# A two-layer hybrid encoder on one core: split output projection, HGRN levels in 32-key tiles, earlier first norm

## What was changed

The first norm's sums of squares move from ScalarE and GpSimd to VectorE. In the first feed-forward block of a layer ScalarE splits the fourth and fifth units (the third to fifth are `n0 + 2` to `n0 + 4`) ahead of the norm's scale and not behind it, and VectorE ahead of the first gating. The parameter work of S5 goes to later steps of that block (ScalarE at 1 and 3, VectorE at 2 and 4). The HGRN levels up to size 16 multiply blocks of 32 keys with the queries of the same block; sizes 32 and 64 multiply the needed keys alone and are copied into place. The output projection is split like the other weights, in 16 quarters (`OUT_PARTS`), and its three inputs too; the buffers of the next block are freed by those splits.

```diff
-IN_QUARTERS = QUARTERS * IN_UNITS
+IN_QUARTERS = QUARTERS * (IN_UNITS + OUT_UNITS)
+OUT_PARTS = [(0, 3), (1, 3), (0, 0), (1, 0), (3, 3), (3, 0), (2, 3), (2, 0),
+             (0, 1), (0, 2), (1, 1), (1, 2), (2, 1), (2, 2), (3, 1), (3, 2)]
...
+BLK = 32
+NBLK = P // BLK
+SMALL = [size for size in LEVELS if 2 * size <= BLK]
...
-                    sp.wait_ge(out_unit_done, l * OUT_UNITS + p + 1)
+                    sp.wait_ge(in_lo_written, l * IN_QUARTERS + IN_UNITS * QUARTERS + (10, 12, 14)[p])
                     load(l * UNITS + FFN_UNITS + IN_UNITS + OUT_UNITS + p, p)
...
-            sum_squares(0, first=True)
...
+                pool.memset(attn[:, :, :], 0.0).then_inc(attn_cleared, 1)
...
                     split_hi(n0 + 2, v0, 2)
+                else:
+                    split_hi(n0 + 3, v0 + 1, 0)
+                    split_hi(n0 + 4, v0 + 1, 1)
                 e.wait_ge(sums_done, norm + 1)
                 e.activation(ln_ms[:, :], bank(3)[:, 0:T], ACT.Ln, scale=1.0 / D, bias=eps[:, :]
                              ).then_inc(rstd_steps, 1)
                 e.wait_ge(rstd_steps, rstd_step)
                 e.activation(rstd[:, :], ln_ms[:, :], ACT.Exp, scale=-0.5).then_inc(rstd_ready, 1)
-                split_hi(n0 + 3, v0 + 1, 0)
-
-            def ffn_steps(f, n0, v0, ahead, between=lambda: None, later=lambda: None):
+                if norm:
...
+                for i in range(ITERS - 2):
+                    if i:
+                        gated(i, i % 2, first=i == 1)
+                    split_three(i, first=i == 0)
+                    if i in stages:
+                        stages[i]()
...
-            for m in range(KT):
-                square(0, m, first=True)
...
-                def parameters():
+                def step_sizes():
 
                     e.wait_ge(par_loaded, l * 16 + 16)
                     e.activation(rows[:, 7, :], prm("row_step"), ACT.Exp)
                     e.activation(s5s[:, 0, :], prm("log_step"), ACT.Exp).then_inc(s5_dt, 1)
-                    e.wait_ge(s5_args, l * 2 + 1)
+
+                def functions():
+
+                    e.wait_ge(s5_args, l * 2 + 2)
                     e.activation(mag[:, :], s5s[:, 1, :], ACT.Exp).then_inc(s5_funs, 1)
                     e.activation(lbs[:, 2:4, :], lbs[:, 0:2, :], ACT.Exp).then_inc(s5_funs, 1)
-                    e.wait_ge(s5_args, l * 2 + 2)
+                    e.wait_ge(row_args, l + 1)
+                    e.activation(rows[:, 0, :], rows[:, 0, :], ACT.Exp).then_inc(row_funs, 1)
                     e.activation(s5s[:, 4, :], s5s[:, 3, :], ACT.Sin).then_inc(s5_funs, 1)
                     e.activation(s5s[:, 5, :], s5s[:, 3, :], ACT.Sin, scale=0.5).then_inc(s5_funs, 1)
...
-                ffn_steps(l * 2, l * SPLIT_UNITS, l * VISITS, False, parameters, row_functions)
+                ffn_steps(l * 2, l * SPLIT_UNITS, l * VISITS, False, {1: step_sizes, 3: functions})
...
+                e.wait_ge(lev_read, l * NSTEP + len(SMALL) + 1)
+                e.wait_ge(attn_cleared, l + 1)
+                for g in range(NBLK):
+                    blk = slice(g * BLK, (g + 1) * BLK)
+                    last = e.activation(attn[blk, :, blk], attn_blk[blk, :, :], ACT.Copy)
+                last.then_inc(attn_spread, 1)
...
+                e.activation(s5_hi[:, :, :], s5_out[:, :, :], ACT.Copy).then_inc(s5_hi_ready, 1)
...
-                e.activation(fsq[:, 0, :], bank(4), ACT.Copy).then_inc(mix_fox, 1)
-
+                e.activation(fox_hi[:, :, :], bank(4).rearrange("p (a t) -> p a t", a=2), ACT.Copy).then_inc(fox_hi_ready, 1)
+                split_in(2)
                 e.wait_ge(proj_dve, l * 9 + 9)
                 e.activation(bg[:, :, :], bg[:, :, :], ACT.Silu).then_inc(bg_ready, 1)
+                split_in(4)
+                for hd in range(HEADS):
+                    e.wait_ge(mix_hgrn, l * HEADS + hd + 1)
+                    e.activation(hgrn_hi[:, hd, :], hgrn_out[:, hd, :], ACT.Copy).then_inc(hgrn_hi_ready, 1)
+                split_in(6)
...
+                            if 2 * size == P:
+                                last = pe.matmul(b[0:size, i * size:(i + 1) * size], key[:, hd, t * P:t * P + size],
+                                                 qd[:, hd, t * P + size:(t + 1) * P],
                                                  start=True, stop=True, skip_group_check=True)
-                            else:
-                                c = qd[:, hd, tok].rearrange("p (n s k) -> p n s k", s=2, k=LEVELS[n - 1])
-                                last = pe.matmul(b[:, i * P // 2:(i + 1) * P // 2], key[:, hd, tok], c[:, :, 1, :],
-                                                 start=True, stop=True, skip_group_check=True)
+                                continue
+                            if size == BLK:
+                                for at in range(0, P, 2 * BLK):
+                                    first = t * P + at
+                                    last = pe.matmul(b[at:at + BLK, i * BLK:(i + 1) * BLK], key[:, hd, first:first + BLK],
+                                                     qd[:, hd, first + BLK:first + 2 * BLK],
+                                                     start=True, stop=True, skip_group_check=True)
+                                continue
+                            for at in range(0, P, BLK):
+                                tok = slice(t * P + at, t * P + at + BLK)
+                                if n == 0:
+                                    last = pe.matmul(b[at:at + BLK, i * BLK:(i + 1) * BLK], key[:, hd, tok], bq[:, hd, tok],
+                                                     start=True, stop=True, skip_group_check=True)
+                                else:
+                                    c = qd[:, hd, tok].rearrange("p (n s k) -> p n s k", s=2, k=size)
+                                    last = pe.matmul(b[at:at + BLK, i * BLK // 2:(i + 1) * BLK // 2], key[:, hd, tok],
+                                                     c[:, :, 1, :], start=True, stop=True, skip_group_check=True)
...
-                def project_out(n, tiles, last_part):
-                    for k in tiles:
+                def project_out(c):
+
+                    n, part = OUT_PARTS[c - IN_UNITS * QUARTERS]
+                    w_hi, w_lo = in_hi[c % SLOTS], in_lo[c % SLOTS]
+                    pe.wait_ge(in_lo_written, l * IN_QUARTERS + c + 1)
+                    if part == 0:
+                        pe.wait_ge(fox_lo_ready, l + 1)
+                    if n >= 2:
+                        pe.wait_ge(orn_scaled, l + 1)
+                    for k in (2 * part, 2 * part + 1):
                         if k < 2:
-                            a = fox_out[:, k, :]
+                            a_hi, a_lo = fox_hi[:, k, :], fox_lo[:, k, :]
                         elif k >= 6:
-                            a = s5_out[:, k - 6, :]
+                            a_hi, a_lo = s5_hi[:, k - 6, :], s5_lo[:, k - 6, :]
                         else:
-                            a = hgrn_out[:, k - 2, :]
+                            a_hi, a_lo = hgrn_hi[:, k - 2, :], hgrn_lo[:, k - 2, :]
+                            pe.wait_ge(hgrn_lo_ready, l * HEADS + k - 1)
                         for m in range(2):
-                            last = pe.matmul(out_bank(n)[:, m * T:(m + 1) * T],
-                                             raw[n][:, k * 256 + m * P:k * 256 + m * P + P], a,
-                                             start=k == 6 and m == 0, stop=last_part and k == tiles[-1],
-                                             skip_group_check=True)
-                    if last_part:
-                        last.then_inc(out_unit_done, 1)
+                            w = k % 2 * 256 + m * P
+                            last = three(out_bank(n)[:, m * T:(m + 1) * T], w_hi[:, w:w + P], w_lo[:, w:w + P], a_hi, a_lo,
+                                         k == 6 and m == 0, k == 5)
+                    last.then_inc(in_used, 1)
 
                 pe.wait_ge(oln, l + 1)
-                pe.wait_ge(mix_s5, l + 1)
-                pe.wait_ge(mix_fox, l + 1)
-                for n in range(2):
-                    pe.wait_ge(raw_loaded[n], (l * VISITS + ITERS + 4 + 1) * 16)
-                    project_out(n, (6, 7, 0, 1), False)
-                pe.wait_ge(mix_hgrn, l + 1)
-                for n in range(2):
-                    project_out(n, (2, 3, 4, 5), True)
-                pe.wait_ge(raw_loaded[2], (l * VISITS + ITERS + 4 + 1) * 16)
-                project_out(2, (6, 7, 0, 1, 2, 3, 4, 5), True)
-                pe.wait_ge(raw_loaded[3], (l + 1) * 16)
-                project_out(3, (6, 7, 0, 1, 2, 3, 4, 5), True)
+                pe.wait_ge(s5_lo_ready, l + 1)
+                for c in range(IN_UNITS * QUARTERS, IN_QUARTERS):
+                    project_out(c)
...
                 split_lo(n0 + 2, 2)
+                if f == 0:
+                    first_sums()
```

(211 more changed lines are left out.)

7 lines of the change are left out of this document (1 added, 6 removed).

## The computation

```python
for l in range(DEPTH):                                  # DEPTH = 2
    h = rms_norm(x, ffn1_norm[l])
    x = x + 0.5 * swiglu(h, ffn1_w_gate[l], ffn1_w_up[l], ffn1_w_down[l])   # D_FF = 2816
    h = rms_norm(x, mix_norm[l])
    a_q, a_k, a_v, a_f, b_q, b_f, b_i, b_g, c_u = jnp.split(h @ w_in[l], IN_SPLITS, axis=-1)
    o_a = fox_attention(rms_norm(q), rms_norm(k), v, a_f + bias)    # 4 heads x 64, causal softmax
    o_b = rms_norm(hgrn2(b_q, b_f, b_i, lb)) * silu(b_g)            # 4 heads, key 128, value 128
    o_c = s5_block(c_u, ...)                                        # complex diagonal scan, GLU
    x = x + jnp.concatenate([o_a, o_b, o_c], axis=-1) @ w_out[l]
    h = rms_norm(x, ffn2_norm[l])
    x = x + 0.5 * swiglu(h, ffn2_w_gate[l], ffn2_w_up[l], ffn2_w_down[l])
```

## Where the time went without the edit

| | |
|---|---|
| median of three runs | 1073.03 us (1072.99 to 1074.38) |
| profiled execution, its own time | 1073.09 us |
| its span in the trace | 1071.3 us |
| TensorE busy (matmul) | 1053.6 us, 98% of the span |
| VectorE busy | 654.3 us, 61% |
| ScalarE busy | 505.5 us, 47% |
| GpSimd busy | 210.4 us, 20% |
| mean granted TensorE clock | 0.998 |
| DMA | 178.37 MB, mean 167 GB/s |

### Profiler output for the unedited kernel

The page is one execution under the profiler, slowest core; times in us unless marked ns, Lnnn a source line. Parts: engine busy times, 40 slices in busy tenths (PEclk is TensorE's granted clock), DMA queues, the critical chain, the costliest instruction groups (busy, mean ns, idle before and its releaser), DMA issues.

```text
span 1071.3 us, 21293 instructions
## 1 busy us (share of the span) xinstructions
PE 1053.6 (98%) x8990; PEld 1032.1 (96%) x8990; DVE 654.3 (61%) x807; ACT 505.5 (47%) x590; POOL 210.4 (20%) x296
## 2 busy tenths in 40 slices
PE   8899999999999999999999999999999999999998
PEld 7899999999988999999999999999998899999998
DVE  4567666788743556555566666667976355555554
ACT  5555434555543743343464743347445445434332
POOL 3005998100000100000010089941000010000000
PEclk9999999999999999999999999999999999999999
DMA  7545455434222464555556445453432155455541
GB/s 291 214 157 196 162 198 189 158 120 158 84 114 92 184 232 161 196 170 187 192 180 232 170 183 182 171 196 119 159 119 80 79 196 197 164 191 188 184 175 40
DMA packets 26828, 178.37 MB, mean 167 GB/s; under 512 B 3120, under 2 KB 4144, under 8 KB 5776
## 3 DMA queue, kind: packets, MB, share of 16 engines
q1 hardware_dynamic: 25632, 173.03, 44.7%
q10 hardware_dynamic: 1008, 4.05, 1.1%
q0 software_dynamic: 128, 0.44, 0.1%
HBM read 176.46 MB, written 1.05 MB: 166 GB/s over the span
## 4 chain that ended last, share of the span: by engine, by line
PE 90%; DVE 4%; ACT 2%; DMA 1%; issue 1%; POOL 1%; SPq 0%; DVEq 0%; ACTq 0%; POOLq 0%
PE ps L786 26%; PE ps L787 26%; PE ps L788 26%; PE ps L1147 5%; PE ps L978 2%; DVE lo L1178 1%; ACT hi L556 1%; DMA raw<-stream 1%; PE ps L939 1%; POOL sumsq L413 1%; PE ps L1043 0%; PE ps L1039 0%; DVE sc L1559 0%; PE ps L1000 0%; SPq L340 0%
## 5 line engine op out<-in xcount | busy, mean ns | idle before, releaser
L1178 DVE TENSOR_TENSOR lo<-raw,hi 128x2048 fp32r<-128x2048 f32 x130 | 303.8, 2342 | 291.4 <-ACT hi L556 291.4
L786 PE MATMUL ps<-xg_hi,hi 128*128 128x256 f32 x1408 | 400.5, 284 | 5.2 <-DVE lo L1178 4.9
L787 PE MATMUL ps<-xg_lo,hi 128*128 128x256 f32 x1408 | 399.2, 283 | 0.0
L788 PE MATMUL ps<-xg_hi,lo 128*128 128x256 f32 x1408 | 399.1, 283 | 0.0
L556 ACT ACTIVATE hi<-raw 128x2048 fp32r<-128x2048 f32 x130 | 247.2, 1907 | 252.6 <-PE ps L788 220.6
L786 PEld LDWEIGHTS ps<-xg_hi,hi 128*128 128x128 f32 x1408 | 270.9, 192 | 5.9 <-DVE lo L1178 5.1
L787 PEld LDWEIGHTS ps<-xg_lo,hi 128*128 128x128 f32 x1408 | 271.0, 192 | 0.2
L788 PEld LDWEIGHTS ps<-xg_hi,lo 128*128 128x128 f32 x1408 | 271.0, 192 | 0.0
L786 PE MATMUL ps<-act_hi,hi 128*128 128x256 f32 x704 | 199.6, 284 | 4.1 <-DVE act_lo L1216 4.1
L787 PE MATMUL ps<-act_lo,hi 128*128 128x256 f32 x704 | 199.2, 283 | 0.0
L788 PE MATMUL ps<-act_hi,lo 128*128 128x256 f32 x704 | 199.2, 283 | 0.0
(11 more groups left out here) (298 smaller groups left out, 1285.0 us busy)
## 6 DMA issues: line engine op xcount, KB each, us to landing
raw<-stream SPq DMA_DIRECT2D x160, 1024.0 KB, 4.8
par<-params ACTq DMA_DIRECT2D x2, 1463.0 KB, 6.2
raw<-stream SPq DMA_DIRECT2D x8, 256.0 KB, 7.0
rows<-stream SPq DMA_DIRECT2D x2, 1024.0 KB, 6.9
x<-xT ACTq DMA_DIRECT2D x4, 256.0 KB, 6.3
out<-x SPq DMA_DIRECT2D x8, 128.0 KB, 2.0
con<-consts POOLq DMA_DIRECT2D x1, 321.5 KB, 6.6
mask<-masks POOLq DMA_DIRECT2D x1, 112.0 KB, 6.3
```

The lines of the kernel that those rows point to most:

```text
L786: pe.matmul(acc, w_hi, a_hi, start=start, stop=False, skip_group_check=True)
L787: pe.matmul(acc, w_hi, a_lo, start=False, stop=False, skip_group_check=True)
L788: return pe.matmul(acc, w_lo, a_hi, start=False, stop=stop, skip_group_check=True)
L1178: v.tensor_tensor(lo[slot][:, :], raw[slot][:, :], hi[slot][:, :].bitcast(F32), ALU.subtract).then_inc(lo_written, 1)
```

## Timing with the edit

Faster: a run takes 1.7% less time than it did.

The median fell from 1073.45 to 1055.72 us (1054.9 to 1056.5), ratio 0.9834, 95% interval 0.9817 to 0.9851: 17.7 us faster, where 29 us were forecast and 1053 us was the upper end of the range. The profiled execution spans 1054.1 us.

A forecast was written before the change was run, and what follows sets the result against it. The prediction took TensorE to bound the kernel, busy for 1053.6 of 1071.3 us. Its gains summed to 31 us, less 2 us for new waits: 1073 - 31 + 2 = 1044 us, range 1035 to 1053.

The forecast's parts named there:

- the start: First norm's sums (2.6 us of TensorE waiting) and later split of fourth and fifth units (4.9 us): both leave the path.
- the levels: HGRN levels in 32-key tiles: 1.73 us a level becomes about 1.0; 6.2 us a layer, about 12 us saved.
- The step that failed: S5 parameter work between the splits: cost up to 4.1 us in five waits; 3 us counted as gain.
- The output projection: Three split passes, 0.36 us per product instead of 0.432, 64 products: 4.6 us a layer, 9.2 us saved.
- The fear that the split chain would run at the pace of the HGRN norm: Output projection's splits, slowed also by late loads: TensorE loses over 16 us a layer, giving 1076 us; slower 0.03.
- The allowance for new waits: ScalarE's and VectorE's 16 more split pairs a layer, next block's loads: 0 to 4 us a layer, 1 taken.

## Looking back

### Why the prediction was wrong

**The main cause.** The kernel gained 17.7 us and not 29 mainly because the change put the S5 parameter work so late that TensorE had to wait for the tables that GpSimd makes from it. With that work one step sooner and all else kept, the kernel took 1044.69 us instead of 1055.72, 11.0 us less. The three other parts gained about what was counted for them: without the short HGRN levels the changed kernel took 1066.55 us (10.8 us lost), without the split output projection 1065.01 us (9.3), without the new start 1065.86 us (10.1). Together 10.8 + 9.3 + 10.1 - 11.0 = 19.2 us, 1.5 us more than the change gained. Where those 1.5 us lie was not tried. The sum sets the S5 work against a place one step sooner, and its old place (`angles` and `coefficients` at steps 1 and 2 of VectorE) was not run in the changed kernel; and the run without the new start had a fall of the clock that the trace of the kernel before does not show.

That the kernel with the S5 work one step sooner comes out at 1044.69 us, where 1044 us were forecast for the whole change, is partly luck: the start brought 2.6 us more than was counted, the S5 work next to nothing of its 3 us, and the levels 1.2 us less.

**The step that failed** is the one that counted a gain of 3 us for moving the S5 work, out of 4.1 us of waits for the gated activations. It looked at the place that the work left, and neither at the place it went to nor at what hangs on its end. Behind VectorE's coefficients GpSimd makes the tables of S5 for some 90 us, and TensorE needs them at the end of the block. That chain had 27 us to spare; the change began it 25.3 us later and at the same time brought TensorE there 9.3 us sooner by the better start. GpSimd's stretch came out 3.8 us shorter (88.3 us instead of 92.1), so 27 - 25.3 - 9.3 + 3.8 leaves it 3.8 us late, the 3.87 us that the trace shows in the first layer; in the second it is 3.82 us. Even the 3 us did not come: those waits went from 4.1 to 3.6 us. Four of the five moved along with the work, 1.37 and 0.56 us in the first layer before, 1.08 and 0.44 us after; the fifth, 0.59 us in both kernels, is in the first layer's second feed-forward block, which has no S5 work.

**The clock made some waits cost more than their length.** After the wait of 3.87 us the granted clock was 0.50 until about 210 us, and products that start 0.12 us apart started 0.21 us apart. The same work behind the two waits took 4.0 us longer than in the run without them, and so 7.7 us of waits were worth 11.0 us. It worked the same way at the start, and there to the good: taking the new start out cost 10.1 us, though the waits that came back are 6.7 us long; 7.5 us had been counted. A wait of this size does not always do it: the clock stayed at 1.00 behind a wait of 2.6 us in the kernel before and fell to 0.50 behind one of 2.7 us when the new start was taken out. The Trainium skill, page "TensorE: Matmul & The Clock Gate", Part 1, has two states of TensorE's clock, full rate when busy and half rate after idleness; the trace agrees, with 0.50 of the full clock after 4 us at rest.

**The output projection came out as forecast.** 64 products a layer at 0.36 us instead of 0.432 us were to save 4.6 us; the stretch went from 27.63 to 22.9 us, and taking the part out cost 9.3 us where 9.2 were summed. The fear that the split chain would run at the pace of the HGRN norm did not come true: TensorE waits for none of the 16 quarters.

**The levels were forecast nearly right, by two errors that cancel.** A level of 64 passes over 32 keys was to take about 1.0 us, from a product of 128 passes in 1.94 us; but those passes have 64 columns and the level's have 16. It takes 0.67 to 0.74 us, so the products save more. But TensorE now waits 3.8 us in two layers for keys that VectorE makes between the levels, 0.6 us before. 12 us were summed, 10.8 us measured. The Trainium skill, page "TensorEngine Tiling (Array Packing)", section Key Properties, states that different tiles can load weights and multiply in parallel. The trace agrees: on the chain 64 passes of 16 columns through 128x32 tiles took 0.67 us, 0.010 us each, while 16 passes of 64 columns over 128 keys, the same 1024 columns, took 1.73 us, 0.108 us each.

**The allowance for new waits** was 2 us in all, put at the split chain of the output projection. They came elsewhere: 7.7 us for S5's tables and 3.2 us more for keys. The allowance, at most 4 us a layer, was for splits on ScalarE and VectorE; no term of the sum and no bound of the range of 1035 to 1053 us looked at GpSimd.

### What to carry to other kernels

Before work is moved to a later place, follow what its result releases to the place that needs it at the end, on every engine: an engine that is busy for 20% of the span can hold a chain of 90 us with 27 us to spare. When one part of a change brings the main engine sooner to a place and another sends a side chain there later, the two shifts add, and the slack has to hold both. A wait of TensorE behind which its clock falls costs more than its length, here 11.0 us for 7.7. And a wait that a piece of side work causes can go along with that work when it is moved.

### What the runs showed that was not expected

GpSimd's instructions stretch while VectorE subtracts. The 128x256 product at 181.39 us took 2.67 us, while its neighbours of the same shape took 0.74 us. In VectorE's timeline of the kernel after stands beside it:

```profile
181.06 2.53 DVE L1227 TENSOR_TENSOR lo<-raw,hi 128x2048 fp32r<-128x2048 f32 x1 [3.34 <-ACT hi L575]
```

GpSimd's instruction ends at 184.06 us, just behind VectorE's at 183.59 us. It is no single case. While the tables of the first layer are made, VectorE runs 13 such subtractions in the kernel after, and exactly 13 of GpSimd's instructions take over 2 us, one beside each subtraction and ending at most 0.5 us behind it. Even an instruction on 128x8 elements, 0.20 us long elsewhere, took 2.13 us. In the kernel before it is 16 and 16, which fits its longer chain of 92.1 us. The Trainium skill, page "GPSIMD Engine Reference", section Key points, says that GpSimd shares its SBUF interfaces with VectorE and contends with its instructions that have two SBUF inputs; the pair above agrees, 2.67 against 0.74 us. That the tables would end in time without the splits beside them was not tried.

The size-32 level, with 32 passes, took 0.70 us, about as long as a level of 64 passes. Its passes have 32 columns instead of 16, so 1024 columns in all as well, and they fill two of the four blocks of 32 rows in the output where the others fill four. Either may be the reason; it was not tried by itself.
